# The entry of a layer: parameters and first-norm factors made ahead of the clearing of the semaphores, the input in four transfers

**Trace summary.** The page is one execution under the profiler, slowest core; times in us unless marked ns, Lnnn a source line. Parts: engine busy times, 40 slices in busy tenths (PEclk is TensorE's granted clock), DMA queues, the critical chain, the costliest instruction groups (busy, mean ns, idle before and its releaser), DMA issues.

```text
span 4652.9 us, 65532 instructions
## 1 busy us (share of the span) xinstructions
PE 4295.0 (92%) x20162; PEld 3504.9 (75%) x20162; DVE 2697.0 (58%) x5793; ACT 1528.6 (33%) x2418; POOL 1963.6 (42%) x1210
## 2 busy tenths in 40 slices
PE   6879888899999998999978798888999999999998
PEld 5738666688888887888756386666888888878887
DVE  4143622237586867888741436232475868678887
ACT  3311434333333333333333114343333333333332
POOL 3322033434343435777433210333343434367774
PEclk9967688999999999999988676889999999999999
DMA  3200011224353537999622000112243535379996
GB/s 117 90 0 1 28 73 73 84 73 145 126 198 125 201 122 268 343 339 333 253 92 90 0 1 28 73 73 91 73 145 124 201 122 202 120 285 343 337 341 244
DMA packets 218275, 695.15 MB, mean 149 GB/s; under 512 B 28032, under 2 KB 60800, under 8 KB 209936
## 3 DMA queue, kind: packets, MB, share of 16 engines
q1 hardware_dynamic: 132320, 448.83, 27.6%
q0 software_dynamic: 45888, 138.58, 7.8%
q10 hardware_dynamic: 39920, 105.92, 6.1%
HBM read 590.44 MB, written 102.79 MB: 149 GB/s over the span
## 4 chain that ended last, share of the span: by engine, by line
PE 63%; issue 23%; POOL 7%; DVE 3%; ACT 2%; DVEq 1%; ACTq 1%; POOLq 1%; DMA 0%
PE PS L447 16%; PE PS L448 16%; PE PS L449 16%; POOL u_lo L1655 6%; PE PS L499 2%; PE PS L808 1%; PE PS L489 1%; PE PS L629 1%; PE PS L628 1%; PE PS L593 1%; PE PS L579 1%; PE PS L723 1%; PE PS L623 1%; PE PS L618 1%; PE PS L656 1%
## 5 line engine op out<-in xcount | busy, mean ns | idle before, releaser
L1655 POOL TENSOR_TENSOR u_lo<-u_raw,u_hi 128x1024 fp32r<-128x1024 f32 x256 | 624.4, 2439 | 970.7 <-ACT u_hi L1079 970.7
L447 PE MATMUL PS<-h_hi,u_hi 128*128 128x512 f32 x2048 | 806.0, 394 | 2.4 <-POOL u_lo L1655 1.3
L448 PE MATMUL PS<-h_lo,u_hi 128*128 128x512 f32 x2048 | 797.3, 389 | 0.0
L449 PE MATMUL PS<-h_hi,u_lo 128*128 128x512 f32 x2048 | 797.2, 389 | 0.0
L1592 POOL TENSOR_TENSOR w_lo<-wring,w_hi 128x512 fp32r<-128x512 f32 (+1 forms) x352 | 459.2, 1309 | 619.9 <-ACT w_hi L864 616.9
L447 PE MATMUL PS<-v_hi,g_hi 128*128 128x512 f32 x1536 | 602.6, 392 | 22.8 <-DVE g_lo L1549 22.8
L448 PE MATMUL PS<-v_lo,g_hi 128*128 128x512 f32 x1536 | 601.6, 392 | 0.0
L449 PE MATMUL PS<-v_hi,g_lo 128*128 128x512 f32 x1536 | 601.2, 391 | 0.0
L1079 ACT ACTIVATE u_hi<-u_raw 128x1024 fp32r<-128x1024 f32 x256 | 271.1, 1060 | 949.1 <-PE PS L449 891.9
L1160 ACT ACTIVATE v_hi<-v_raw 128x1024 fp32r<-128x1024 f32 x256 | 271.6, 1061 | 568.6 <-PE PS L449 560.2
L1673 POOL DMA_INDIRECT v_row<-in_expert_v,row_index x256 | 382.6, 1495 | 167.6 <-DVE X L1559 110.0
(11 more groups left out here) (299 smaller groups left out, 7233.6 us busy)
## 6 DMA issues: line engine op xcount, KB each, us to landing
u_raw<-in_expert_u SPq DMA_DIRECT2D x256, 512.0 KB, 3.5
v_raw<-in_expert_v SPq DMA_DIRECT2D x256, 512.0 KB, 7.8
wring<-in_weights SPq DMA_DIRECT2D x44, 2048.0 KB, 7.8
acts_dram<-act_ring ACTq DMA_DIRECT2D x256, 256.0 KB, 2.1
saved<-acts_dram SPq DMA_DIRECT2D x64, 768.0 KB, 11.6
gates_dram<-gstage ACTq DMA_DIRECT2D x16, 2048.0 KB, 7.5
gates<-gates_dram SPq DMA_DIRECT2D x64, 512.0 KB, 6.2
crow_all<-crow_dram ACTq DMA_DIRECT2D x2, 2048.0 KB, 8.0
```

The source lines that it names most:

```text
L447: mm(bank_ap, a_hi, b_hi, start=first, stop=False)
L448: mm(bank_ap, a_hi, b_lo, start=False, stop=False)
L449: return mm(bank_ap, a_lo, b_hi, start=False, stop=final)
L1655: g.tensor_tensor(u_lo[:, slot, :], u_raw[:, slot, :], u_hi[:, slot, :].bitcast(f32), ALU.subtract).then_inc(ulo_ready, 1)
```

**Starting point.**

| what | value |
|---|---|
| runs | 4652.38 us (4649.85 to 4658.05) |
| profiled execution | 4654.71 us, span 4652.9 us |
| busy share | PE 92%, DVE 58%, POOL 42%, ACT 33% |
| idle-rich stretch at the start, 0 to 40.7 us | PE busy 5.87 us, ACT 9.53 us, DVE 8.28 us |
| the same around the layer boundary, 2320.6 to 2361.6 us | PE busy 5.92 us, ACT 9.57 us, DVE 7.74 us |
| first matmul of the projection | at 42.90 us and at 2363.76 us |
| weights (2,048 KB), request to landing, median | 7.8 us |
| first weight request of the second layer | at 2328.34 us |
| span after the last residual addition (4638.79 us) | 14.1 us |

**Computes.**

```python
def rms_norm(x, gain):
    xf = x.astype(jnp.float32)
    y = xf * lax.rsqrt(jnp.mean(xf * xf, axis=-1, keepdims=True) + EPS)
    return (y * gain.astype(jnp.float32)).astype(x.dtype)

for l in range(DEPTH):          # DEPTH = 2
    h = rms_norm(x, mix_norm[l])
    x = x + hybrid_mixer(h, w_in[l], ...)        # gated delta rule + forgetting attention
    h = rms_norm(x, xattn_norm[l])
    x = x + memory_cross_attention(h, mem, ...)
    h = rms_norm(x, ffn_norm[l])
    x = x + peer_ffn(h, w_pq[l], ...)            # 128 x 128 experts, top 16 of each of 8 heads
```

**Patch.** X is loaded in four transfers with a semaphore each, and SyncE waits for all four before it requests weights. ScalarE requests the first layer's `par` as soon as the constants are there, and squares each tile of X when that tile has landed. SyncE requests the second layer's `par` after the third norm (in both layers, always the last layer's). The squares and factors for the next layer's first norm are made by ScalarE after the last stage of a layer, ahead of `layer_end`; this is done after the last layer too, where nothing reads them. In the loop ScalarE only signals `rstd_ready`.

```diff
         def _(sp):
-            sp.dma_start(X[:], x.rearrange("(t p) d -> p t d", p=P)).then_inc(x_loaded, 16)
+            for t in range(NT):
+                sp.dma_start(X[:, t, :], x[t * P:(t + 1) * P, :]).then_inc(x_loaded[t], 16)
+            for t in range(NT):
+                sp.wait_ge(x_loaded[t], 16)
             with nc.sync.Fori(0, DEPTH) as l:
...
                 sp.wait_ge(stage_done, 4 * (S_NORM3 + 1))
+                sp.dma_start(par[:], params[DEPTH - 1]).then_inc(par_loaded, 16)
...
-                fn(rstd_col[:, cols], rstd_col[:, cols], ACT.Exp, bias=zero_col, scale=-0.5).then_inc(rstd_ready, tiles)
+                return fn(rstd_col[:, cols], rstd_col[:, cols], ACT.Exp, bias=zero_col, scale=-0.5)
...
             act.wait_ge(const_loaded, 16)
-            act.wait_ge(x_loaded, 16)
+            act.dma_start(par[:], params[0]).then_inc(par_loaded, 16)
+            for t in range(NT):
+                act.wait_ge(x_loaded[t], 16)
+                squares(t, X[:, t:t + 1], 1)
+            rstd(0, NT)
             with nc.scalar.Fori(0, DEPTH) as l:
-                act.dma_start(par[:], params[bass.ds(l, 1)].rearrange("l p n -> (l p) n")).then_inc(par_loaded, 16)
-                act.wait_ge(par_loaded, l * 16 + 16)
                 act.sem_inc(raw_stored, 8)
...
-                squares(0, X, NT)
-                rstd(0, NT)
+                act.drain().then_inc(rstd_ready, NT)
                 stage_end(act, l, S_NORM1)
...
                 stage_end(act, l, S_PEER)
+                squares(0, X, NT)
+                rstd(0, NT)
                 layer_end(act, l)
```

More of the change, by code:

```diff
@@ L287, in trunk_kernel @@
         place_f = area("place_f", 24448, N_SLOTS)
-        x_loaded, const_loaded, out_stored = sem("x_loaded"), sem("const_loaded"), sem("out_stored")
+        x_loaded, const_loaded, out_stored = [sem(f"x_loaded{t}") for t in range(NT)], sem("const_loaded"), sem("out_stored")
         par_loaded, mem_loaded, keys_loaded = sem("par_loaded"), sem("mem_loaded"), sem("keys_loaded")
@@ L1008, in _ @@
                 squares(2 * NT, memx, MT)
-                rstd(NT, NT + MT)
+                rstd(NT, NT + MT).then_inc(rstd_ready, NT + MT)
                 stage_end(act, l, S_NORM2)
@@ L1064, in _ @@
                 squares(2 * NT + MT, X, NT)
-                rstd(2 * NT + MT, NT)
+                rstd(2 * NT + MT, NT).then_inc(rstd_ready, NT)
                 stage_end(act, l, S_NORM3)
@@ L1226, in _ @@
             dve.drain()
-            dve.wait_ge(x_loaded, 16)
+            for t in range(NT):
+                dve.wait_ge(x_loaded[t], 16)
             with nc.vector.Fori(0, DEPTH) as l:
```

**After the run.** The edit hardly moved the run time (-0.39%).

The changed kernel takes 4635.41 us (median of 5 runs, 4626.42 to 4639.2) against 4652.44 us for the kernel before (5 runs, 4649.85 to 4658.05): ratio 0.9961, 95% interval 0.9946 to 0.9976. That is 17 us faster (11 to 25 us by the interval), with 15.5 us forecast. The profiled execution has a span of 4637.1 us, 15.8 us under that of before.

A forecast was written before the change was run, and what follows sets the result against it. At both layer entries every engine, not TensorE, was taken to wait for one serial chain ending in the first norm. Terms 12.5 + 12.5 - 9.4 gave about 15.5 us less, 4637 us; range 4630 to 4645 us.

The forecast's parts named there:

- First entry: Start of first layer: ScalarE starts at about 8.6 us, ends near 18 us with parameters there; gain about 12.5 us.
- Second entry: Boundary to second layer: 9.4 us of squares and factors, 7 us clearing, 1 to 4 us re-entry; gain 11 to 14 us.
- The price of the moved squares: Squares and factors take 9.4 us before the boundary's clearing, and delay the last store of X by 9.4 us.
- the strongest way to the other side: TensorE's clock stays lower for 100 matmuls longer (0.43 us instead of 0.23): 20 us lost, 4657 us; no separate chance.

**Why the prediction was right, and where it was not.**

**The main cause is the parameters of the layer.** Before, 51.5 KB of parameters were requested at the head of each layer, and a serial chain stood behind them: ScalarE waited for them before its squares and factors, so that VectorE started the first norm at 31.03 us, and at the boundary 35.40 us after the start of the last residual additions. With the parameters alone requested at the head again, and all the rest of the change kept, the kernel took 4649.54 us against 4648.53 us for the kernel before (ratio 0.9999, 0.9987 to 1.0011). With the squares and factors alone put back at the head it took 4626.78 us (ratio 0.9951, 0.9934 to 0.9967), at least as fast as the full change (0.9961, 0.9946 to 0.9976, and 0.9963 in a second set of runs); against the kernel before, its first norm started 10.3 us earlier (20.76 us), its boundary was 11.1 us shorter (24.35 us), and its end was the same.

**Why so small a transfer cost so much.** The parameters took 9.7 and 10.6 us from request to landing before, with two 2,048 KB groups of weights requested ahead of them from another queue. These are the landing times in the kernel before at the start and at the boundary (line, engine, operation, count, KB, us to landing), and between them the requests at the boundary:

```profile
par<-in_params ACTq DMA_DIRECT2D x1, 51.5 KB, 9.7
```

```profile
2328.34 1.72 SPq L375 DMA_DIRECT2D wring<-in_weights  x2
2331.50 0.36 ACTq L882 DMA_DIRECT2D par<-in_params  x1
```

```profile
par<-in_params ACTq DMA_DIRECT2D x1, 51.5 KB, 10.6
```

With the weights held back at the start the parameters took 3.8 us, and with the weights requested 0.25 us behind them 8.1 us. In the packet records of the kernel before, 130 packets of weights start between the first and the last of the 128 packets of parameters at the first entry, and 125 at the boundary, about one for one; the last packet of parameters ends 2.0 and 1.2 us ahead of the last packet of weights (20.74 against 22.72 us, 2341.05 against 2342.28 us). The Trainium skill, "DMA: Bandwidth & Descriptors", section "Queues, rings and completion order", says that each DMA engine takes turns between the queues that have work, a packet at a time. The packet records agree with that. So the parameters were stretched by the weights rather than kept until all 4 MB had landed. Requested early, the landing is hidden in either order: with the weights not held behind X the first norm started at 16.99 us, against 17.36 us in the full change.

**First entry: right.** A gain of about 12.5 us was forecast, 13.67 us were measured (31.03 to 17.36 us). The constants landed at 7.55 us instead of 8.01, and ScalarE began at 7.93 us, where about 8.6 us was forecast. The weights were in time: the first matmul of the projection came 11.9 us after the start of the norm, as before.

**Second entry: right in its order of events, at the upper bound in size.** A gain of 11 to 14 us was forecast, 14.11 us were measured (35.40 to 21.29 us). The squares and factors delayed the clearing by less than the 9.4 us forecast, as the next paragraph shows, while the way from the end of the clearing to the norm took 3.9 us (2318.63 to 2322.51), the long end of the 1 to 4 us forecast. (The forecast's 9.4 us after 2320.6 us also end at 2330.0 and not at 2330.2 us, which changes nothing.) The weights, requested 0.9 us after the end of the clearing, did not hold up the projection: its first matmul came 11.9 us after the start of the norm, as before.

**The price of the moved squares: too high.** The prediction charged 9.4 us ahead of the clearing and again at the end of the program. The end grew by 6.46 us (18.20 to 24.66), and at the boundary the clearing began 6.8 us after X was final (2305.31 to 2312.12), where before it began after 0.3 us (2320.58 to 2320.90): 6.5 us each time. Two things were left out. No table load stands in front of the first square there (in the kernel before, one of 1.28 us did at 21.62 and at 2342.47 us). And ScalarE's queue gives its signal for the end of the layer at about 2312.0 us, 1.5 us before its last activation ends (2313.24 + 0.30 us).

**What the prediction did not separate.** It gave each entry one sum, and did not say which part of the change carries it: the early parameters or the moved squares. With the squares back at the head the first entry lost 3.40 us and the boundary 3.06 us, and the end gained 6.47 us. Over two layers the move ahead of the clearing is worth nothing, because one of its three executions serves no layer.

**Where the rest went, and what was luck.** The three places gave 13.67 + 14.11 - 6.46 = 21.3 us in the profiled execution, while the medians moved by 17 us. That the forecast of 15.5 us came so near is in part luck: it charged about 3 us too much for the moved squares at each of two places, and it had no term for the bodies of the layers. In the profiled execution the second layer's body took 7.1 us more than before (2289.93 against 2282.81 us), with 12.5 us more at TensorE's lower clock level of 1.2 GHz (345.2 against 332.7 us); at half speed that is, by an estimate from these two numbers, up to 6.3 us of it. A second profile of the same kernel had 2287.16 us and 338.7 us, and the kernel that does not hold the weights behind X, with the same second layer and the same boundary, 2279.18 us and 313.6 us. So not every execution of this second layer gives time back, and the longest bodies go with the most time at the lower level; whether the change makes that more likely is not shown. The whole runs of the changed kernel spread over 13 us, and the interval of the gain, 11 to 25 us, holds 21.3 us as well as 15.5 us. That the clock would wipe out the gain, the strongest way to the other side, did not come; what decides when such a stretch comes is open.

**What to carry to other kernels.**

A small transfer that a whole stage waits for should be requested as soon as its buffer is free, and not beside the big transfers of that stage; here 51.5 KB of parameters requested again at the head of the layer cost 7.4 us at the first entry and 11.3 us at the boundary. Work that is moved ahead of a barrier still lies on the path when everybody waits at that barrier; count it once for each pass through the barrier, the last one too, before calling it hidden. Put back one half of a two-part change at a time: this shows which half gains.

**What was not expected of the hardware.**

A semaphore increment in ScalarE's queue, with no drain in front of it (the instruction by which this kernel waits for an engine's own earlier work), ran while a table load was still under way: the increment came at 2311.99 us, GpSimd began to clear at 2312.12 us, and the activation queued before the increment ran from 2313.24 us. Whoever hands over data by such an increment needs a drain first, as the changed kernel has at the head of its loop.

The turn of the layer loop costs GpSimd 3.08 us in the changed kernel (3.89 us in the chain of the kernel before), and ScalarE and VectorE resume at about the same moment (2321.95 and 2322.09 us), while SyncE's queue issues its next weights 0.9 us after the end of the clearing (2318.66 to 2319.56 us). The cause of this difference was not tried.
